# Copies out on ScalarE's queue, bias sums moved ahead, and a norm transposed by DMA in a hybrid layer on eight cores

## The edit

Copies out to `xt_d` of the preceding tiles and of the first own tile are issued by ScalarE after its own evictions instead of by SyncE; the buffer's layout puts the four `j` of a step side by side, so that a run is 512 bytes instead of 128, in the copy back of y also; the two halves of `xt_d` have a semaphore each. The bias sums on VectorE stand ahead of the output maps `Om` and the power tables. The first norm of the next tile is transposed by four DMA transposes issued by SyncE. In tiles 1 to 7 the x_B product stands ahead of `wo`, and its weight is loaded first. Some of GpSimd's conversions change place.

```diff
+OUT_ORDER = (("xB", 0), ("wo", 0), ("wo", 1), ("wo", 2), ("n", 0), ("wo", 3), ("n", 1), ("v", 0), ("n", 2), ("v", 1),
+             ("n", 3), ("v", 2), ("v", 3))                  # tiles 1 to 7; tile 0 keeps the old order as OUT_FIRST
...
+    def by_step(t):
+        return t.rearrange("p j f -> p (j f)").rearrange("p (s j c) -> p s j c", s=8, j=4)
...
+    def chunks_out(engine, i, XT):
+        engine.wait_ge(A_xt, 4 * i + 4)
+        if i >= 2:
+            engine.wait_ge(L_u[i % 2], 16 * (i // 2))
+        engine.dma_start(out=xt_d[i % 2].rearrange("s p j c -> p s (j c)"),
+                         in_=by_step(XT).rearrange("p s j c -> p s (j c)")).then_inc(S_xt[i % 2], 16)
...
-        def chunks_out(i, XT):
-            sync.wait_ge(A_xt, 4 * i + 4)
-            if i:
-                sync.wait_ge(L_u, 16 * i)
-            sync.dma_start(out=xt_d[i % 2].rearrange("s p j c -> p j s c"),
-                           in_=XT.rearrange("p j (s c) -> p j s c", c=64)).then_inc(S_xt, 16)
...
-            sync.dma_start(out=yT(tt).rearrange("p j (s c) -> p j s c", c=64),
-                           in_=y_d[tt % 2].rearrange("(s h) (q j) c -> (h q) j s c", h=16, j=4)).then_inc(L_yt, 16)
+            sync.dma_start(out=by_step(yT(tt)).rearrange("p s j c -> p s (j c)"),
+                           in_=y_d[tt % 2].rearrange("(s h) (q j) c -> (h q) s (j c)", h=16, j=4)).then_inc(L_yt, 16)
...
-                    if 0 <= k + LEAD < NTILES:
-                        chunks_out(k + LEAD, XT_prev[k + LEAD])
...
-            take(tt, "wo", 0)
+            if tt < LAST:
+                sync.wait_ge(E_f, 24 * tt + 24)
+                for b in range(4):
+                    s, v = rows_ready(n_norm1(tt + 1, b))
+                    sync.wait_ge(s, v)
+                    sync.dma_start_transpose(out=hTa[:, :, b * 128:(b + 1) * 128], in_=hb[:, b, :]).then_inc(L_hT[b], 16)
...
             if tt:
+                if tt < LAST:
+                    load(tt + 1, "wB")
+                take(tt, "wo", 0)
...
-            if i in (2, 4, 6):
-                convert(("d", 0, i // 2 - 1))
+            if i == 1:
+                cast(("f", 1))
+            if 2 <= i <= 5:
+                convert((("d", 0, 0), ("d", 0, 1), ("d", 0, 2), ("d", 1, 0))[i - 2])
...
-                if m % 2 and tt < LAST:
-                    transpose_norm(n_norm1(tt + 1, m // 2))
...
+                    if q == 3:
+                        chunks_out(a, i - 1, XT_prev[i - 1])
...
-            if tt < LAST:
-                for b in range(4):
-                    norm_out(n_norm1(tt + 1, b), hTa, E_f, 24 * tt + 24)
+            if 0 < tt < LAST:
+                own_xB_out(tt + 1)
...
+        v.wait_ge(E_bias, 2)
         v.wait_ge(L_g, 16)
+        for g in range(8):
+            v.scalar_tensor_tensor(out=biasT[:, g, :], in0=bank(("bias", g // 4))[:, (g % 4) * 128:(g % 4 + 1) * 128],
+                                   scalar=lnbT[:, g:g + 1], in1=bsb[:, g, :], op0=M, op1=A).then_inc(V_bias, 1)
+        v.wait_ge(V_bias, 8)
         ts_(bghT, bgluT, 0.5)
...
         v.memset(e3, 0.0).then_inc(V_tab, 1)
-        v.wait_ge(E_bias, 2)
-        v.wait_ge(L_g, 16)
-        for g in range(8):
-            v.scalar_tensor_tensor(out=biasT[:, g, :], in0=bank(("bias", g // 4))[:, (g % 4) * 128:(g % 4 + 1) * 128],
-                                   scalar=lnbT[:, g:g + 1], in1=bsb[:, g, :], op0=M, op1=A).then_inc(V_bias, 1)
-        v.wait_ge(V_bias, 8)
```

More of the change, by code:

```diff
@@ L41 @@
 Y_AFTER = (9, 13, 17, 21)
-OUT_ORDER = (("wo", 0), ("wo", 1), ("wo", 2), ("n", 0), ("wo", 3), ("n", 1), ("xB", 0), ("n", 2), ("v", 0), ("n", 3),
+OUT_FIRST = (("wo", 0), ("wo", 1), ("wo", 2), ("n", 0), ("wo", 3), ("n", 1), ("xB", 0), ("n", 2), ("v", 0), ("n", 3),
              ("v", 1), ("v", 2), ("v", 3))
+OUT_ORDER = (("xB", 0), ("wo", 0), ("wo", 1), ("wo", 2), ("n", 0), ("wo", 3), ("n", 1), ("v", 0), ("n", 2), ("v", 1),
+             ("n", 3), ("v", 2), ("v", 3))
 class Alloc:
@@ L262, in build_program @@
     L_wBg = sem("L_wBg")
+    L_hT = [sem(f"L_hT{b}") for b in range(4)]
     L_x = [[sem(f"L_x{s}{b}") for b in range(4)] for s in range(2)]
@@ L266, in build_program @@
     S_o = [sem(f"S_o{b}") for b in range(4)]
-    S_xt, L_u, S_ye, L_yt, S_k, L_T = sem("S_xt"), sem("L_u"), sem("S_ye"), sem("L_yt"), sem("S_k"), sem("L_T")
+    S_ye, L_yt, S_k, L_T = sem("S_ye"), sem("L_yt"), sem("S_k"), sem("L_T")
+    S_xt = [sem(f"S_xt{i}") for i in range(2)]
+    L_u = [sem(f"L_u{i}") for i in range(2)]
     C = [sem(f"C{s}") for s in range(NSLOT)]
@@ L304, in n_norm2, with on_pe, rows_free @@
         return NPN + (8 if tt < LAST else 4) + 8 * tt + b
+    def on_pe(n):
+        if n < NPN + 4:
+            return n + 1
+        tt, b = divmod(n - NPN - 4, 8) if n < n_norm2(LAST, 0) else (LAST, n - n_norm2(LAST, 0) + 4)
+        return NPN + 4 + 4 * tt + max(b - 3, 0)
+    def rows_free(n):
+        if NPN + 4 <= n < n_norm2(LAST, 0) and (n - NPN - 4) % 8 < 4:
+            tt, b = divmod(n - NPN - 4, 8)
+            return L_hT[b], 16 * (tt + 1)
+        return E_n, on_pe(n)
     def rows_ready(n):
@@ L427, in build_program @@
             count_bank(("mB", tt, m), V_mB, 8 * tt + m + 1)
-            if m % 2 and tt < LAST:
-                n = n_norm1(tt + 1, m // 2)
-                count_bank(("n", n), A_ev, n + 1)
+        if 0 < tt < LAST:
+            count_load(("wB", tt + 1), E_x, 4 * (NTILES + tt + 1) + 4)
         for h in range(2):
             count_load(("wo", tt, h), E_wo, 8 * tt + 6 + h + 1)
+        if tt == 0:
+            count_load(("wB", tt + 1), E_x, 4 * (NTILES + tt + 1) + 4)
         if tt < LAST:
-            count_load(("wB", tt + 1), E_x, 4 * (NTILES + tt + 1) + 4)
             count_v_loads(tt + 1)
-        for what, b in OUT_ORDER:
+        for what, b in (OUT_ORDER if tt else OUT_FIRST):
             if what == "wo":
@@ L440, in build_program @@
             elif what == "n":
-                count_bank(("n", n_norm2(tt, b)), A_ev, n_norm2(tt, b) + 1)
+                count_bank(("n", n_norm2(tt, b)), A_ev, on_pe(n_norm2(tt, b)))
             elif what == "v" and tt < LAST:
@@ L509, in build_program, with copied @@
     lo, hi = slice(0, 64), slice(64, 128)
+    def by_step(t):
+        return t.rearrange("p j f -> p (j f)").rearrange("p (s j c) -> p s j c", s=8, j=4)
+    def copied(i):
+        return S_xt[i % 2], 16 * (i // 2 + 1)
+    def chunks_out(engine, i, XT):
[4 more added lines that the diff above has]
+                         in_=by_step(XT).rearrange("p s j c -> p s (j c)")).then_inc(S_xt[i % 2], 16)
     def sp_program(sync):
@@ L549, in sp_program @@
         sync.dma_start(out=dcol[0:16, :], in_=k_d[:, :]).then_inc(L_ws, 16)
-        def chunks_out(i, XT):
-            sync.wait_ge(A_xt, 4 * i + 4)
-            if i:
-                sync.wait_ge(L_u, 16 * i)
-            sync.dma_start(out=xt_d[i % 2].rearrange("s p j c -> p j s c"),
-                           in_=XT.rearrange("p j (s c) -> p j s c", c=64)).then_inc(S_xt, 16)
         def chunks_in(i, U):
-            sync.wait_ge(S_xt, 16 * (i + 1))
+            sync.wait_ge(*copied(i))
             if NU <= i < NTILES:
@@ L563, in chunks_in @@
             sync.dma_start(out=U.rearrange("p g c -> p (g c)"),
-                           in_=xt_d[i % 2].rearrange("s (h q) j c -> (s h) (q j c)", q=8)).then_inc(L_u, 16)
+                           in_=xt_d[i % 2].rearrange("s (h q) j c -> (s h) (q j c)", q=8)).then_inc(L_u[i % 2], 16)
         def chunks_back(tt):
@@ L636, in sp_program @@
                 keep("v", 0)
-        chunks_out(NTILES, XT_own(0))
         chunks_in(NTILES, U_own(0))
@@ L658, in sp_program @@
                 take(tt, "mB", half)
-            take(tt, "wo", 0)
-            if tt:
-                take(tt, "wo", 1)
-            if tt < LAST:
+            if tt < LAST:
[4 more added lines that the diff above has]
+                    sync.dma_start_transpose(out=hTa[:, :, b * 128:(b + 1) * 128], in_=hb[:, b, :]).then_inc(L_hT[b], 16)
+            if tt:
+                if tt < LAST:
+                    load(tt + 1, "wB")
+                take(tt, "wo", 0)
+            else:
+                take(tt, "wo", 0)
                 load(tt + 1, "wB")
-            if tt == 0:
-                take(tt, "wo", 1)
+            take(tt, "wo", 1)
             if tt < LAST:
@@ L669, in sp_program @@
             if tt == 0:
-                chunks_out(NTILES + 1, XT_own(1))
+                chunks_out(sync, NTILES + 1, XT_own(1))
                 chunks_in(NTILES + 1, U_own(1))
@@ L677, in sp_program @@
                 if fc == 0 and 0 < tt < LAST:
-                    chunks_out(NTILES + tt + 1, XT_own(tt + 1))
+                    chunks_out(sync, NTILES + tt + 1, XT_own(tt + 1))
             for h in range(2):
@@ L760, in pool_program @@
             if i == 6:
-                cast(("f", 1))
                 g.wait_ge(E_kt, 8)
@@ L768, in pool_program @@
             norm(n_norm1(0, b))
```

(45 more changed lines are left out.)

## The program it belongs to

```
h = RMSNorm(x); proj = h @ w_in            # [u_A | v_A | x_B | gate_A | gate_B]
y_A = gelu(u_A) * (W_s @ LayerNorm(gelu(v_A)) + bias)     # within blocks of 128 frames
y_B = GLU(gelu(state_space(x_B)))          # 32 groups of 16 channels, 64 complex states
m = sigmoid(gate_A) * (y_A @ P_A) + sigmoid(gate_B) * (y_B @ P_B)
x = x + m @ w_out
x = x + (silu(h2 @ w_g) * (h2 @ w_u)) @ w_d,  h2 = RMSNorm(x)
out = RMSNorm(x)                           # 1024 wide, FFN 2816 wide, 8 x 4096 tokens
```

## Baseline

| | before |
|---|---|
| median of 3 (lowest to highest) | 2188.96 us (2187.19 to 2190.95) |
| profiled execution: its time, its span | 2189.26 us, 2187.3 us |
| spans of the 8 cores | 2163.7 to 2187.3 us |
| busy: PE, DVE, ACT, POOL | 1945.6, 1126.6, 670.4, 247.2 us |
| DMA packets, those under 512 B | 167384, 111408 |

### One profiled run, no edit

One profiled execution on the slowest core, in us unless ns is written; L12 is line 12 of the kernel. 1 busy time (PEld: TensorE's weight loads), 2 busy tenths in 40 slices (PEclk: granted clock), 3 DMA queues, 4 the chain that ended last, 5 costly groups with the idle time before them and its releaser, 6 DMA issues.

```text
span 2187.3 us, 33866 instructions; the slowest of 8 cores (2163.7 to 2187.3 us)
## 1 busy us (share of the span) xinstructions
PE 1945.6 (89%) x10980; PEld 937.3 (43%) x10980; DVE 1126.6 (52%) x2064; ACT 670.4 (31%) x1131; POOL 247.2 (11%) x389
## 2 busy tenths in 40 slices
PE   2464647696999999999999999999999999999897
PEld 1242323342444444444444444444444444444443
DVE  7833658534437462747174717381647254725412
ACT  6453212341133413341234123411441144213210
POOL 6634000110001000100011001100110010000001
PEclk9787868798999999999999999999999999999999
DMA  7748986879964545554655365536553655454342
GB/s 217 156 105 156 146 201 147 213 174 199 253 202 179 182 143 183 198 160 148 193 212 154 131 197 197 184 111 202 212 158 132 198 193 188 135 174 174 141 132 103
DMA packets 167384, 376.57 MB, mean 172 GB/s; under 512 B 111408, under 2 KB 111792, under 8 KB 135856
## 3 DMA queue, kind: packets, MB, share of 16 engines
q1 hardware_dynamic: 162176, 340.85, 48.7%
q0 software_dynamic: 5040, 33.56, 10.1%
HBM read 351.57 MB, written 62.13 MB: 189 GB/s over the span
## 4 chain that ended last, share of the span: by engine, by line
PE 77%; DMA 8%; DVE 8%; issue 3%; SPq 1%; ACT 1%; POOL 1%; DVEq 0%; POOLq 0%; ACTq 0%
PE ps L1066 14%; PE ps L901 14%; PE ps L1049 13%; PE ps L1042 13%; PE ps L1022 5%; PE ps L1000 5%; PE ps L834 4%; DMA arena<-w_f 4%; PE ps L842 3%; PE ps L1007 2%; DVE arena L1341 2%; DMA xt_d<-arena 2%; DMA arena<-xt_d 2%; SPq L586 1%; PE ps L891 1%
## 5 line engine op out<-in xcount | busy, mean ns | idle before, releaser
L901 PE MATMUL ps<-arena 128*128 128x512 bf16 x1536 | 345.8, 384 | 6.7 <-DVE arena L1575 6.0
L1049 PE MATMUL ps<-arena 128*128 128x512 bf16 x1408 | 337.1, 383 | 15.1 <-DMA arena<-w_f 15.1
L1042 PE MATMUL ps<-arena 128*128 128x512 bf16 x1408 | 338.0, 384 | 8.3 <-DMA arena<-w_f 6.8
L1066 PE MATMUL ps<-arena 128*128 128x512 bf16 x1408 | 305.2, 379 | 0.0
L715 POOL TENSOR_TENSOR arena<-arena 128x1 f32<-128x1 f32 x160 | 52.7, 329 | 1681.8 <-ACT arena L1086 1466.7
L1315 ACT ACTIVATE arena<-ps 128x512 f32<-128x512 f32 x176 | 104.4, 597 | 430.7 <-PE ps L1042 401.0
L901 PEld LDWEIGHTS ps<-arena 128*128 128x128 bf16 x1536 | 149.9, 99 | 187.9 <-issue 19.9
L1086 ACT ACTIVATE arena<-arena 128x1024 bf16<-128x1024 f32 x160 | 168.9, 1056 | 168.2 <-DVE arena L1711 101.9
L1049 PEld LDWEIGHTS ps<-arena 128*128 128x128 bf16 x1408 | 138.6, 99 | 185.5 <-issue 22.7
L1774 DVE TENSOR_TENSOR arena<-arena,ps 128x512 bf16<-128x512 f32 x176 | 120.0, 686 | 187.2 <-PE ps L1049 185.1
L1066 PEld LDWEIGHTS ps<-arena 128*128 128x128 bf16 x1408 | 137.3, 98 | 164.5
(11 more groups left out here) (148 smaller groups left out, 2013.7 us busy)
## 6 DMA issues: line engine op xcount, KB each, us to landing
arena<-w_d SPq DMA_DIRECT2D x193, 1024.0 KB, 6.0
arena<-w_f POOLq DMA_DIRECT2D x24, 1024.0 KB, 18.0
w_d<-arena SPq DMA_DIRECT2D x23, 1024.0 KB, 12.1
arena<-w_d SPq DMA_DIRECT2D x35, 512.0 KB, 5.0
arena<-x_prev SPq DMA_DIRECT2D x32, 512.0 KB, 6.6
arena<-x_own SPq DMA_DIRECT2D x32, 512.0 KB, 6.3
out<-arena SPq DMA_DIRECT2D x32, 512.0 KB, 2.9
arena<-w_d SPq DMA_DIRECT2D x16, 768.0 KB, 6.3
```

Of the source, the lines that this page charges most:

```text
L901: t = pe.matmul(bank(key), w[:, k, i * 128:(i + 1) * 128], hTa[:, k, :], start=(k == 0), stop=(k == 7))
L1042: t = pe.matmul(bank(key), w[:, k, ff * 128:(ff + 1) * 128], hTb[:, k, :], start=(k == 0), stop=(k == 7))
L1049: t = pe.matmul(bank(key), w[:, k, ff * 128:(ff + 1) * 128], hTb[:, k, :], start=(k == 0), stop=(k == 7))
L1066: t = pe.matmul(bank(("d", tt, h, b)), act[:, f, b * 128:(b + 1) * 128], w[:, fi, :], start=(f == 0), stop=(f == NF - 1))
```

## Forecast, written ahead of the run

TensorE's own work bounds from about 490 us; before that, DRAM copies and queue order. Start gains 55 less 12 us: 2189 - 43 - 12.6 - 4 = 2129 us; predicted 2130 us, between 2092 and 2168 us.

## Measured

Faster: a run takes 2.7% less time than it did.

The changed kernel takes 2128.06 us (median of 4 runs, 2124.67 to 2136.18) against 2189.09 us for the kernel before in the same runs: ratio 0.9727, 95% interval 0.9698 to 0.9755, that is 60 us less.

What follows compares the result with a forecast made beforehand.

Steps and rivals of the forecast that it cites:

- The bias sums: Start: with VectorE's sums ahead of the maps, TensorE's 27.66 us wait goes; state sums start near 126 instead of 156 us.
- The gain in the pass: Pass over the preceding half: ends near 250 us against 307 us, some 55 us gained.
- the later gains: Later tiles: 12.6 us from replacing TensorE's transposes by transfers, some 4 us from shorter copies back.
- The copies out: Preceding tiles: ScalarE's queue, weaker wait and 512-byte runs leave 14 to 16 us for each of eight tiles.
- The 12 us off for late weights: First tile: weights read as float32 arrive late, the DMA row being at nine tenths; 12 us off the gain.
- The transposes: Later tiles: TensorE's groups of 0.45 us, four in each of seven tiles, go; 12.6 us gained, no wait expected.
- the strongest way to slower: Transposing transfers take some 12 us each, last 35 us late in six tiles: about 2340 us; slower by over 0.2%, chance 0.11.
- The copies back of y: Later tiles: shorter copies back save some 4 us more.
- The reading of the page: TensorE is almost without a gap from about 490 us, so only its own work counts there.

## Afterwards

### Why the prediction was right

The prediction was 2130 us and the kernel takes 2128 us, faster for the reason given in the main: the pass over the preceding tiles was a row of waits, and it is shorter. That the sum came out so well is luck in part. The gain in the pass was taken too small and the later gains too large, and one part of the change that counts as much as those it named was left out.

**The main cause.** In that pass each tile's projection x_B is copied out to DRAM and back in another order. The state swap that ends the pass moved from 318.3 to 249.0 us (mean of eight cores), 69 us. The first own tile took back 16 us of them and the later tiles gave 9 us more. What shrank is the time in which a finished x_B stood until its copy out was issued: summed over nine copies (mean of eight cores) it was 174 us before and is 17 us now. In the kernel before, seven of the eight copies out behind the first were issued 0.1 us after the landing of the copy in of the tile before, on all eight cores. So copies out and in went one behind the other; the change waits only for the copy in two before. The copies out themselves did not get shorter: from issue to landing the nine took 96 us before and take 119 us now.

ScalarE, which has one buffer for x_B in the first five of these tiles, waited 92.4 us for copies out and now waits 26.3 us; TensorE in turn waited for ScalarE, 73 us before in the two costliest groups of such waits on the slowest core. New are 13.6 us in which ScalarE waits for copies in, since its own queue issues the copies out.

No single edit carries the gain. Put back alone in the changed kernel, the bias sums cost 25 us, the old places of GpSimd's weight transfers 30 us, and the runs of 128 bytes in the copies out 40 us, more in sum than the 60 us gained. Done alone in the old kernel, the long runs gave 12 us, the moved transfers 8 us, and the moved transfers and the bias sums together 27 us. These three kernels keep the old wait, and a finished x_B still stands 145 to 164 us in them. The weaker wait was neither put back nor done alone, so its own worth is not shown; the traces point to it. It is not enough with short runs: with it and ScalarE's queue, but runs of 128 bytes, x_B stood for 12 us only, yet the nine copies took 179 us and the kernel 2169 us.

**The bias sums: right.** It was said that TensorE's wait of 27.66 us goes and that the state sums start near 126 instead of 156 us. They start at 129.0 instead of 155.3 us, and with the sums last again the kernel took 2154 us.

**The copies out: the end right, the gain too small, the reason in part.** The pass was to end near 250 us at 14 to 16 us for each tile; the swap is at 252 us on the slowest core, (252 - 129) / 8 = 15.4 us for each tile. But the gain of 55 us was counted from 307 us, where the old chain of waits is in a product of the first own tile; the swap stood at 322.7 us on that core, so the gain is 70 us. The rate was put down to VectorE's sums and TensorE's products alone. VectorE is busy for 88 of those 123 us, and ScalarE waits 34 us in them for copies, which the sum put at nothing; that part of the match is luck.

The gain was put down to ScalarE's queue, a weaker wait and long runs together. With the copies out issued from SyncE's queue again, and long runs and the weaker wait kept, the kernel took 2134 us, which can't be told from the change. So ScalarE's queue was no cause worth counting. The 19.24 us that passed in the old chain while SyncE issued eight other transfers went all the same: they hold SyncE's queue for 8.0 us in that kernel, 31.7 us before. The long runs count, as the 2169 us without them show. The Trainium skill, page "DMA: Bandwidth & Descriptors", section Specifications, gives 512 B as the smallest transfer at line rate. The trace here agrees in direction: a median copy out took 7.1 us with runs of 128 bytes and 4.9 us with 512 where only this differed, and 19.2 against 11.3 us with ScalarE's queue and the weaker wait.

**Left out: GpSimd's transfers.** The prediction gave no term to the moved conversions. In the old kernel five transfers start within 3 us at 172 us and three more at 246 us, beside the copies out. With these places put back in the changed kernel it took 2159 us. This is the step that failed: the long copy out of 25.66 us was to go by the queue, the wait and the runs, and what ran beside it was not looked at. With the long runs alone the longest copy out stayed at 20.6 to 25.7 us on the eight cores; with GpSimd's transfers moved alone it fell to 15.1 to 17.5 us.

**The 12 us off for late weights: right in size, another reason.** The first own tile takes 312.9 instead of 297.3 us, 15.6 us more. It was put down to weights read as float32. What decides it is the place of two conversions: all kernels run here with these two behind the first tile's casts take 311 to 320 us for the tile, and all with them ahead of it 297 to 300 us. Behind the casts, TensorE's down product waits for a weight that it did not wait for before:

```profile
PE ps L1103 <- DMA arena<-w_d: 11.8, 1, 11.8
```

With only these two put back the tile took 298.3 us, yet the pass ahead of it 20 us more, and the time was 2132 us.

**The transposes: right in mechanism, a little large.** A transfer lands in a median of 3.2 us and TensorE waits for none of them, where the strongest way to slower had 12 us each. 0.45 us for each group gave 12.6 us over seven tiles, of which six lie behind the first own tile (10.8 us). That stretch is 9 us shorter than with the norm on TensorE and the old order of products, the first own tile is no shorter (312.9 against 311.9 us), and the timed comparison of the two (ratio 0.9727 for both, interval 0.9681 to 0.9772) doesn't resolve it.

**The copies back of y: wrong, but small.** 4 us were expected, from no row. TensorE's longest wait at that place, ahead of the first GLU product of the first own tile, was 15.7 us before and is 15.3 us now.

**The reading of the page.** TensorE was said to be almost without a gap from about 490 us on; the old row of slices has a six from 492 to 547 us and nines behind it. No term hangs on this.

### What to carry to other kernels

Where one engine stands for a buffer to be copied out, part the delay in two: until the copy is issued, and until it lands. An issue that follows another landing by 0.1 us each time names the wait that holds it. Then look for everything else that makes the copy late: the length of its runs, who else starts transfers in the same microseconds, and what held its producer. Take them away together, since each alone can show little of its worth, and put each back alone, the waits too. When the chain of waits names a slow transfer, read the issues of the other queues in that stretch before its own form is blamed. A transfer moved out of one stage can be paid in the next one, as the two conversions here: 20 us less in the pass, 15 us more in the tile behind it.

### What was not expected of the hardware

A transpose of 128 x 1024 bfloat16 by DMA, SBUF to SBUF, landed in a median of 3.2 us beside weight loads; in the first own tile, where GpSimd's casts run, the median was 14.9 us on the slowest core and 5.8 to 11.8 us on the others. Copies of the same 512 KB took between 3.9 and 32.4 us in one run. In the kernel with short runs the cores of one program lay 52 to 65 us apart in its four executions, with the change 15 to 23 us.
